# One of four token tiles of a dense product-key expert layer is served by gathered rows on VectorE

### What does this kernel compute?

```
def peer_ffn(h, w_query, sub_keys, u_tab, v_tab):
    q = (h @ w_query).reshape(B, L, 8, 2, 128)
    s = einsum('blhtd,htnd->blhtn', q, sub_keys)      # 8 heads, two halves, 128 keys each
    s1, i1 = top_k(s[:, :, :, 0], 16);  s2, i2 = top_k(s[:, :, :, 1], 16)
    cand_s = s1[..., :, None] + s2[..., None, :];  cand_i = i1[..., :, None] * 128 + i2[..., None, :]
    top_s, pos = top_k(cand_s, 16);  idx = cand_i at pos;  gate = softmax(top_s)
    # per token: 8 x 16 = 128 chosen experts out of 16384
    a = gelu(einsum('tkd,td->tk', u_tab[idx], h))
    return einsum('tk,tkd->td', gate * a, v_tab[idx])
```

### What was edited?

Tile 0 leaves the dense products. Its routing makes 128 indices per token (`idx`), GpSimd gathers for each of the 128 choices one u row per token by an indirect DMA (128 rows of 4 KB, L1850), and VectorE takes the dot product with the token's h, which ScalarE has put into PSUM (L1908, an instruction over 128x1024 and a short one that writes the sum). In the value stage GpSimd gathers the v rows alike (L1857), and VectorE adds each, weighted, to a sum in PSUM (L2051). The dense products have three tiles, 384 columns; the stored activations and gates shrink alike. Gates go through TensorE as one fp32 product of 128 columns per token, and ScalarE evicts a whole job at once, so that the low parts, their GpSimd multiply and the VectorE add (L1807, L1917) are gone. The loops over the tiles are written out: the jobs of tiles 1, 2 and 3 begin at chunks 34, 69 and 104. u has three slots in place of two.

```
-    BUSY = JOBS * STEPS // KT
-    FIRST_LEAD, LEAD = 12, 9
+    START = {1: 34, 2: 69, 3: 104}
+    ROUTE_DOTS = {0: 0, 1: 18, 2: 18, 3: 18}
+    JOB_DOTS = {1: 24, 2: 24, 3: 26}
+    def gather_after(j):
+        return 18 if j < R_SLOTS else math.ceil(times[j - R_SLOTS] + 1) + 2
 # ScalarE
+                def evict(t, q):
+                    half = SET * q // HALF
...
+                    e.wait_ge(g_done, job(t, q) + 1)
+                    at = SET * q % HALF
+                    e.activation(stage[half][:, :, at:at + SET], g_bank(job(t, q)).rearrange("p (t n) -> p n t", t=SET),
+                                 ACT.Copy).then_inc(staged, 1)
+                round_u(2)
+                for n in range(NKEY):
...
+                    gelu(n)
+                    if n == 12:
+                        exp_gates(0)
+                    for t in range(1, TT):
+                        if n == START[t] - 5:
+                            exp_gates(t)
+                        for q in range(JOBS):
+                            if START[t] + (STEPS * (q + 1) - 1) // KT == n:
+                                evict(t, q)
...
 # GpSimd
+                def gather_row(j):
+                    if j >= R_SLOTS:
+                        e.wait_ge(dotted, j - R_SLOTS + 1)
+                    e.indirect_dma_start(row_slot[j % R_SLOTS], None, u_rows,
+                                         bass.IndirectOffsetOnAxis(ap=idx[:, j:j + 1], axis=0)).then_inc(row_got[j % R_SLOTS], 16)
+                for n in range(2, NKEY):
+                    for j in ((2 * n - 4, 2 * n - 3) if n < 6 else (n + 2,)):
+                        if j < KK:
+                            gather_value(j)
+                    split_value(n)
 # VectorE
+                def dot(some=1):
+                    for _ in range(some):
...
+                        e.wait_ge(row_got[j % R_SLOTS], 16 * (j // R_SLOTS + 1))
+                        e.tensor_tensor_reduce(out=slot, in0=slot, in1=h_own, scale=1.0, scalar=0.0, op0=ALU.mult, op1=ALU.add,
+                                               accum_out=dots[:, j:j + 1]).then_inc(dotted, rows_done.one())
+                route(0)
+                for t in range(1, TT):
+                    route(t)
+                    spread(t)
...
+                for n in range(NKEY):
+                    if n + 1 < NKEY:
+                        gate(n + 1)
+                    low(n)
+                    add_value(n)
 # TensorE
-                            mm = e.matmul(k.bank[n % 2][:, :], a[:, n % 2, q, :], b[:, q, :],
+                            mm = e.matmul(out, a[n % U_SLOTS][:, q, :], b[:, 1:TT, q, :],
+                def spread(t, q):
+                    n = job(t, q)
+                    if n >= 2:
+                        e.wait_ge(staged, n - 1)
+                    e.wait_ge(oh_ready, 2 * n + 2)
+                    for a in range(SET):
+                        mm = e.matmul(g_bank(n)[:, a * NKEY:(a + 1) * NKEY], first[:, q % 2, a, :], second[:, q % 2, a, :], start=True, stop=True)
+                    mm.then_inc(g_done, 1)
...
+                    for t in busy:
+                        for part in range(KT // STEPS):
+                            spread(t, (n - START[t]) * (KT // STEPS) + part)
+                            experts(n, part * STEPS, (part + 1) * STEPS)
```

More of the change, by code:

```diff
@@ L1615, in peer_experts @@
         ut = k.at("peer_u")
+        u_rows, v_rows = (k.i[n].rearrange("l e d -> (l e) d") for n in ("peer_rows", "peer_v"))
+        row_slot = [rows[:, n, :] for n in range(6)]
+        value_slot = [stages[:, 1, n * DM:(n + 1) * DM] for n in range(8)]
+        R_SLOTS, V_SLOTS = len(row_slot), len(value_slot)
         lowest = -3.0e38
         G_BANK = 4
+        h_own, own_sum = k.pair[3][:, :], k.pair[0][:, :]
         selT = [k.bank[2][:, a * P:(a + 1) * P] for a in range(3)]
-        gate_hi = k.bank[2][:, 3 * P:4 * P]
@@ L1632, in g_part, with due_in_jobs, dot_times @@
-        def g_part(q, pair, part):
-            return g_bank(q, pair)[:, :].rearrange("p (t a n) -> p a n t", t=2, a=2)[:, part, :, :]
+        ROUTE_DOTS = {0: 0, 1: 18, 2: 18, 3: 18}
+        JOB_DOTS = {1: 24, 2: 24, 3: 26}
+        def due_in_jobs(t, q):
+            return (q + 1) * JOB_DOTS[t] // JOBS - q * JOB_DOTS[t] // JOBS
+        def dot_times():
+            times, at = [], 15.0
+            for t in range(1, TT):
+                n = ROUTE_DOTS[t]
+                end = START[t] - 1.0
+                times += [at + (end - at) * x / n for x in range(n)]
+                for q in range(JOBS):
+                    times += [START[t] + q / 2] * due_in_jobs(t, q)
+                at = START[t] + JOBS / 2
+            return times
@@ L1747, in tile @@
-                    for n in range(CHUNKS - tail, CHUNKS):
-                        gelu(t, n, last)
-                        own = PIECES if last else PIECES - LATER
-                        for piece in range(own):
-                            if piece * tail // own == n - CHUNKS + tail:
-                                store_gates(t, 1, piece)
-                        if last and n >= CHUNKS - 2:
-                            round_value(0, n - CHUNKS + 2)
-                    store_act(t, CHUNKS - 1)
@@ L1907, in tile @@
-                    settle()
-                    e.tensor_tensor(gate_lo[:, :], selT[2], gate_r[:, :].bitcast(F32), ALU.subtract).then_inc(step, tl.one())
-                    e.tensor_copy(gate_hi, gate_r[:, :].bitcast(F32)).then_inc(step, tl.one())
-                    settle()
-                    def stage_job(q):
-                        e.wait_ge(high_staged, t * (2 * JOBS) + 2 * q + 2)
-                        for pair in range(2):
-                            at = SET * q % HALF + 2 * pair
-                            there = stage[SET * q // HALF][:, :, at:at + 2]
-                            e.tensor_tensor(there, there, g_part(q, pair, 1), ALU.add).then_inc(staged, 1)
+                    assert stops.n == STOPS
@@ L1934, in _, with gate @@
+                        dot(due_in_jobs(t, q))
                 e.tensor_copy(iota_p, k.iota[:, 0:TOPK]).then_inc(ramp_ready, 1)
                 e.wait_ge(ramp_ready, 1)
-                with e.Fori(0, TT - 1) as t:
-                    tile(t)
-                tile(TT - 1)
-                def gate(turn, n):
+                route(0)
+                for t in range(1, TT):
+                    route(t)
+                    spread(t)
+                assert rows_done.n == KK
+                def gate(n):
@@ L2008, in chunk @@
+                def chunk(turn, n, begins, ends):
                     s = n % RING
```

448 lines of the change are left out of this document (236 added, 212 removed).

### Where does the old version spend its time?

How to read it: one execution, slowest core, us unless ns; L and a number is a source line. 1 busy time by engine, 2 the same in 40 slices (tenths; PEclk the granted TensorE clock), 3 DMA queues, 4 the chain that set the end, 5 groups by cost and what they waited for, 6 DMA issues and landing times. The chain is left out here.

```text
span 4283.9 us, 57205 instructions
## 1 busy us (share of the span) xinstructions
PE 4101.2 (96%) x18808; PEld 3356.0 (78%) x18808; DVE 2567.6 (60%) x4962; ACT 1519.9 (35%) x2716; POOL 2028.2 (47%) x1144
## 2 busy tenths in 40 slices
PE   7889999999999999999988899999999999999999
PEld 6467878888888788888873777778888887888887
DVE  7754416788677455555586534177886674555554
ACT  4263333433434322222233533333334343222222
POOL 4614343655656444444356052446556464444443
PEclk9999999999999999999999899999999999999999
DMA  4113134557575866666430231346574758666664
GB/s 136 36 52 104 62 104 148 180 168 210 156 211 157 258 196 191 191 195 191 132 106 28 67 99 52 103 162 191 161 214 150 208 164 255 190 192 195 190 193 137
DMA packets 505072, 657.31 MB, mean 153 GB/s; under 512 B 294144, under 2 KB 299648, under 8 KB 501376
## 3 DMA queue, kind: packets, MB, share of 16 engines
q1 hardware_dynamic: 203776, 520.12, 38.1%
q10 hardware_dynamic: 301056, 134.24, 11.3%
HBM read 508.49 MB, written 145.75 MB: 153 GB/s over the span
## 5 line engine op out<-in xcount | busy, mean ns | idle before, releaser
L1949 DVE TENSOR_TENSOR t_hots<-t_stages,t_hots 128x512 fp32r<-128x512 f32 x256 | 620.4, 2423 | 605.1 <-ACT t_hots L1763 605.0
L1802 POOL TENSOR_TENSOR t_ul<-t_u,t_uh 128x1024 fp32r<-128x1024 f32 x252 | 608.3, 2414 | 561.1 <-ACT t_uh L1701 561.1
L1974 PE MATMUL bank<-h_high,t_uh 128*128 128x512 f32 x2048 | 803.1, 392 | 15.0 <-ACTq L1771 12.9
L1974 PE MATMUL bank<-h_low,t_uh 128*128 128x512 f32 x2048 | 801.6, 391 | 0.0
L1974 PE MATMUL bank<-h_high,t_ul 128*128 128x512 f32 x2048 | 798.3, 390 | 0.0
L2016 PE MATMUL bank<-t_v_early,t_hots 128*128 128x512 f32 x3072 | 712.3, 391 | 12.5 <-DVE t_hots L1949 12.5
L2016 PE MATMUL bank<-h_high,t_hots 128*128 128x512 f32 x3072 | 706.7, 389 | 0.0
L2016 PEld LDWEIGHTS bank<-t_v_early,t_hots 128*128 128x128 f32 x3072 | 580.4, 189 | 134.3 <-DVE t_hots L1949 13.3
L2016 PEld LDWEIGHTS bank<-h_high,t_hots 128*128 128x128 f32 x3072 | 576.7, 188 | 119.6
L1819 POOL TENSOR_TENSOR t_v_early<-t_stages,t_v_early 128x1024 fp32r<-128x1024 f32 x128 | 306.4, 2394 | 393.8 <-ACT t_v_early L1759 393.8
L1819 POOL TENSOR_TENSOR h_high<-t_stages,h_high 128x1024 fp32r<-128x1024 f32 x128 | 307.7, 2405 | 380.4 <-ACT h_high L1759 380.4
(11 more groups left out here) (394 smaller groups left out, 6058.0 us busy)
## 6 DMA issues: line engine op xcount, KB each, us to landing
t_u<-in_peer_u SPq DMA_DIRECT2D x256, 512.0 KB, 3.6
t_stages<-in_peer_v SPq DMA_DIRECT2D x256, 512.0 KB, 4.1
acts<-t_act ACTq DMA_DIRECT2D x256, 256.0 KB, 3.0
gates<-t_stages ACTq DMA_DIRECT2D x128, 512.0 KB, 5.3
t_stages<-acts SPq DMA_DIRECT2D x256, 256.0 KB, 4.2
t_stages<-gates SPq DMA_DIRECT2D x256, 256.0 KB, 4.4
p_w_raw<-in_peer_wq SPq DMA_DIRECT2D x64, 256.0 KB, 3.1
m_w_raw<-in_w_in SPq DMA_DIRECT2D x48, 256.0 KB, 2.6
```

What stands on the lines that cost most here:

```text
L1802: e.tensor_tensor(ul[:, n % 2, :, :], u[:, n % 2, :, :], uh[:, n % 2, :, :].bitcast(F32), ALU.subtract).then_inc(u_split, 1)
L1949: e.tensor_tensor(al[:, s, :], a_in[:, s, :], ah[:, s, :].bitcast(F32), ALU.subtract).then_inc(act_split, 1)
L1974: mm = e.matmul(k.bank[n % 2][:, :], a[:, n % 2, q, :], b[:, q, :], start=(q == 0 and m == 0), stop=(q == KT - 1 and m == 2))
```

### How fast was the old version?

| what | value |
|---|---|
| median of three runs | 4283.3 us |
| the profiled execution, its span | 4283.9 us |
| PE busy | 4101.2 us, 96% |
| DVE, POOL, ACT busy | 2567.6, 2028.2, 1519.9 us |
| activation stage, layer one | 672.0 to 1437.1 us |
| value stage, layer one | 1442.9 to 2142 us |
| activation stage, layer two | 2817 to 3569 us, and 7 us more to the next stage |
| value stage, layer two | 3576 to 4275 us |
| DMA traffic | 657.31 MB, mean 153 GB/s |

### What was expected?

TensorE was taken to bound the expert layer. Per layer -163 - 175 + 25 + 108 + 20 + 16 + 3 + 13 = -153 us; twice that off 4283.9 gives 3978, stated as 3975 us, range 3840 to 4180.

### Faster or slower?

Faster: a run takes 4.7% less time than it did.

The changed kernel takes 4087.05 us, the median of five executions (4055.52 to 4102.89), beside 4284.61 us for the kernel before on the same chip: a ratio of 0.9528 (95% interval 0.9493 to 0.9563). I had said 3975 us, 3840 to 4180. The direction and the range hold; the forecast is 112 us too fast. The execution that was profiled is the fastest of the five, 4055.5 us with a span of 4053.7 us.

A forecast was written before the change was run, and what follows sets the result against it.

The forecast's parts named there:

- 3072 u products: Activation stage: narrowing products to 384 columns takes each from 0.2275 to 0.174 us, 163 us off a layer.
- TensorE waits for evictions: Activation stage: TensorE's first job of a chunk waits for ScalarE's eviction behind the gelu, 45 x 2.4 = 108 us a layer.
- half clock, activation stage: Gaps of about 2.4 us sometimes lower TensorE's granted clock: 0 to 65 us a layer, taken as 20.
- tile 1's routing: Activation stage: routing with dots between ends at 154 us, TensorE wants it at 138: a wait of 16 us.
- seam: Between the stages: gathered values wait for gate stores and VectorE's list, 3 us more than the 6 of before.
- value stage beyond TensorE: Value stage: DMA time lies around TensorE's 4.1 us a chunk, so 0.1 us a chunk added, 13 us a layer.
- slow dot: Rival, activation stage: a dot takes 2.4 us, 54 us more a layer, 4085 us; chance 0.10.
- dear gather: Rival, both stages: GpSimd writes 128 row addresses itself; at 3 us a gather 4412 us, slower than before; chance 0.12.
- no hold: Rival, activation stage: evictions do not hold TensorE, 2 x (108 + 20) us go, 3720 us; chance 0.10.
- GpSimd's lock: Rival, value stage: GpSimd cannot issue gathers during VectorE's two-input steps, 4.7 us a chunk, 4100 us; chance 0.09.
- 4.6 us: Rival, value stage: DMA bounds it at 4.6 us a chunk, 50 us more a layer, 4075 us; chance 0.13.
- The rival's 4.8 us a chunk: Value stage, other reading: GpSimd's remainder holds VectorE's addition as well, so a chunk takes 4.8 us; no chance of its own.

### Why the prediction came out as it did

The direction held because of the terms read off spacings. The 112 us of error have three places: the clock, a wait that had no term, and the median's distance from the profiled execution. The value stages are right in sum (27 us beyond TensorE against 26) by luck.

| term, layer one | forecast, us | measured, us |
|---|---|---|
| 3072 u products | -163 | -164 (0.174 each) |
| 768 value products fewer | -175 | -175 |
| gates in fp32 | +25 | +25 (0.223 a product) |
| TensorE waits for evictions | +108 | +98 (45 x 2.18) |
| half clock, activation stage | +20 | +66 (longer spacings), some 56 of it behind the evictions' waits |
| tile 1's routing | +16 | 0 (5 in layer two), and 8 by two earlier waits for GpSimd's remainder behind gathers |
| waits for the gelu, mostly behind the stretches of jobs | 0 | some 15 |
| seam | +3 | +2 |
| value stage beyond TensorE | +13 | +3 in layer one, +24 in layer two |

The measured column sums to -122 us, and to -127 without some 5 us of small losses that the stage had before as well; the stages themselves are 126 us shorter (45 us more and 171 less). Layer two's are 104 us shorter, with 69 for the clock, 13 for the gathers and the routing and 24 in the value stage. Together these are the 230 us between the two profiled executions.

*What held.* The narrower products fell on the straight line between 352 and 512 columns. The eviction's wait is 2.01 us idle and 2.18 from spacing to spacing, in 45 places, against 2.4 forecast: the drain, gelu, rounding and eviction were the right parts, and taking the rounding out of it left 1.07 us of 2.01. GpSimd's gathers, 1.2 us forecast, take 0.95 and 1.09 us, the dot 1.21 and a short 0.08 for 1.4, the addition 1.28 for 1.3. With these the rivals of the slow dot, the dear gather and no hold fall by their own rows, and so does GpSimd's lock: the gather at 1704.78 has its 1.09 us although the two-input step of 1704.97 runs beside it, and that at 3705.37 is issued while the two-input step of 3702.88 is still on. The DMA moves 343 GB/s at a share of 0.96 in a chunk of 4.09 us, so 4.6 us was too dear. The Trainium skill, page "DMA: Bandwidth & Descriptors", section "Latency and other measured facts", has 207 GB/s at a pitch of 512 KiB; the 4.8 us a chunk that I had estimated from it did not come. No run here has that load alone. The addition takes 1273 to 1287 ns in all 254 rows. Nearly all of them begin when no remainder is under way, since the step ahead of them was held until its end; but the next remainder begins beside most of them (that of 3706.49 beside the addition of 3705.56) and isn't held by them. The dots, which have one SBUF input too, do begin inside remainders, 45 of the 256, and take 1.2 us there as elsewhere. The Trainium skill, page "SBUF — State Buffer", section "Who interferes with whom", says that an instruction with at most one SBUF input does not take the shared pair; the trace agrees.

*The clock: the step that failed by its size.* I had one gap of 2.67 us with a slow stretch behind it and one of 2.43 us without, and took 20 us out of 0 to 65 for the 45 gaps. They brought some 56 us a layer, near the upper end: with waits of 2.01 us, one to each chunk of the jobs, the granted clock is 0.92 over the stage's 808 us. The other 10 us of slow clock, at the stage's start and behind the two waits for GpSimd, had no term. Two single gaps after busy stretches did not tell what a gap every 8 to 10 us does. Filling the wait or shortening it to 1.07 us removed nearly all of the 56 us, which shows the cause. For two layers that is 66 + 69 - 40 = 95 us in the profiled execution, more than its whole error of 76 (4054 against 3978).

*VectorE in the value stage: a step that failed in part.* I argued that the addition is free of the hold, which is so, and concluded that VectorE fits at 3.5 us a chunk. That sum had one hold a chunk, as if GpSimd's remainder kept still. In the second pattern both two-input steps are held in turn, the cycle is 4.245 us, and VectorE is the bound: 21 us in each stage that falls into it. The rival's 4.8 us a chunk was too dear, and its mechanism (the addition held) did not occur. My 13 us for a layer, put down to the DMA, met 3 us in one and 24 us in the other, for this reason and not for mine.

*Behind the stretches of jobs: a term left out.* ScalarE stores the second half of a tile's gates in eight pieces, one in each of the eight chunks behind its jobs, and there TensorE waits for the gelu, 0.8 to 2.4 us at a time (9 of the 10 waits in layer one lie there or a few chunks later, one at the stage's end). ScalarE stands on its own DMA issues (start us, us):

```profile
1234.67 5.52 ACTq L1752 DMA_DIRECT2D acts<-t_act  x1
...
1240.78 0.49 ACT L1758 ACTIVATE t_act<-pair 128x384 f32<-128x384 f32 x1 [4.78 <-issue]
1240.89 4.73 ACTq L1752 DMA_DIRECT2D acts<-t_act  x1
```

An issue of stored activations takes 5.52 us, where the median is 0.34 us, while the gate stores, the gathered rows and u are under way. From 1230 to 1270 us the DMA moves this; q10 is ScalarE's queue, and its packets have some 320 bytes:

```profile
DMA packets 17654, 13.19 MB, mean 330 GB/s; under 512 B 14828, under 2 KB 15644, under 8 KB 17651
...
q10 hardware_dynamic: 15395, 4.93, 49.1%
```

ScalarE can't start the next gelu meanwhile, and TensorE follows. This was not tested by a run of its own; that the DMA's full load is what delays the issue is argued from these rows.

*Against these errors* the evictions' wait was 10 us a layer too dear and the routing's 16 us were mostly covered. The median of five is 32 us above the time of the profiled execution.

*What stays open.* The changed kernel spreads over 1.2% from run to run, the one before over 0.2%. Two value stages of either kind could give 0 to 42 us of that; how much the clock adds can't be told, since only one execution of a kernel has a trace. What picks the pattern of a value stage isn't known, nor what the two waits for GpSimd's remainder cost.

*The better kernel.* Evictions ahead of the gelu and v rounded one chunk ahead: 3729.25 us, ratio 0.8703 (0.8688 to 0.8717) to before, and 0.8718 when it ran again as a control. That is 13% in place of 4.7%; neither edit touches the arithmetic.

### What carries over to other kernels?

When work leaves the engine that bounds a stage, look first for new places where that engine must stand still: price each by the list of the engine that releases it, everything that stands between the releasing event and the step awaited. Then ask what these waits do to the clock: here 98 us of waits of 2 us, one every 8 to 10 us, brought 56 us of slow clock on top, and waits of 1.07 us in the same places brought next to none. And where two engines exclude each other, don't add their times by the chunk: draw two or three chunks of both in order, with the third engine through which one waits for the other. When an experiment gains less than it should, compare it stage by stage: the filled waits gave their 105 us, and a value stage elsewhere lost 21 of them.

### What did the runs show of the hardware that was not expected?

- TensorE's granted clock: 0.92 over a stage with a wait of 2.01 us in 45 chunks, 0.98 with 45 waits of 1.07 us, 0.98 with none, 0.98 with 42 of the waits of 2.01 us filled by products that nobody uses.
- A gather of 128 rows of 4 KB costs GpSimd 0.95 to 1.09 us; the first lands and is used 7.3 us after its issue (749.02 to 756.33 us).
- A kernel whose engines exclude each other can run a stage in either of two steady patterns, 4.09 and 4.245 us a chunk, and keep it to the stage's end.
- The issue of a store on ScalarE's queue took up to 5.5 us of ScalarE's time in a stretch in which the DMA moved 330 GB/s, where the median is 0.34 us; the longest in the whole trace is 8.8 us.
